# A decoder layer's gate and up projections: seven products of quarter blocks in three of four FFN executions

### What is the reference?

```python
def swiglu(x, w_gate, w_up, w_down):
    return (jax.nn.silu(x @ w_gate) * (x @ w_up)) @ w_down      # 2048 -> 5632 -> 2048

h = layer_norm(ALPHA * h + 0.5 * swiglu(h, ffa_gate, ffa_up, ffa_down), ln_a_g, ln_a_b)
z = h @ w_in + b_in                                             # 2048 -> 5120
... # chunked spatial gating of one part, gated short convolution of the other
h = layer_norm(ALPHA * h + mix @ w_out + b_out, ln_m_g, ln_m_b)
h = layer_norm(ALPHA * h + 0.5 * swiglu(h, ffc_gate, ffc_up, ffc_down), ln_c_g, ln_c_b)
```

### What does the change do?

Three of the four FFN executions (all but the first) form gate and up with the Winograd form of Strassen's scheme. A panel is 256 weight columns by 2,048 input features and is multiplied with all 1,024 tokens. It is seen as 2 x 2 blocks: halves of the contraction (features 0 to 1023, 1024 to 2047), of the columns (128 each) and of the tokens (512 each). Eight products of 8 matmuls become seven. Four sums of weight blocks are made by VectorE for each panel (three in new space behind the panel, one in place); four sums of activation blocks are made by VectorE once for each FFN execution. ScalarE copies a partial sum from one PSUM bank to another, where TensorE goes on accumulating with `start=False`. VectorE adds the fifth product, which ScalarE has copied to SBUF, to two of the results. The first two of the 22 column blocks of each such execution stay in the standard form, as does the whole first FFN.

With this go other changes of layout: all gate and up panels have 256 columns; the hidden groups are (4, 4, 4, 4, 3, 3) blocks of 256 columns in the three executions, (6, 6, 6, 4) in the first; the ring has 43,008 bytes for each partition, not 49,152, which is three panels with their sums; the mixer's 512-column panels are loaded in two parts; the seven products rotate through all 8 PSUM banks, five for each panel.

```diff
-GROUPS = (2, 3, 3, 3)
-RING = 49152
-NSEM = 6
+NPR = F // 256
+GROUPS = {True: (6, 6, 6, 4), False: (4, 4, 4, 4, 3, 3)}
+STD = 2
+RAW = KD * 256 * 2
+EXT = 3 * 8 * 128 * 2
+RING = 3 * (RAW + EXT)
+NSEM = 8
...
+    def pe_eight(self, ps, fresh, lhs, rhs):
+
+        for k in range(8):
+            i = self.nc.tensor.matmul(ps[:, 0:512], lhs(k), rhs(k), start=(fresh and k == 0), stop=(k == 7),
+                                      skip_group_check=True)
+        return i
+
+    def pe_seven(self, P, w, q, kind):
...
+        i = self.pe_eight(A, True, lambda k: raw[:, k, 0:128], lambda k: self.act[:, k, c0:c0 + 512])
+        i.then_inc(self.s_acc, self.mark("acc", ("P1",) + key))
...
+        pe.wait_ge(self.s_dve, self.at("S1", *key))
...
+        i = self.pe_eight(E, True, lambda k: sums[:, 0, k, :], lambda k: self.tsum(0, k))
+        i.then_inc(self.s_acc, self.mark("acc", ("P5",) + key))
+
+        pe.wait_ge(self.s_act, self.at("cAB", *key))
+        pe.wait_ge(self.s_dve, self.at("S2", *key))
...
+        i = self.pe_eight(B, False, lambda k: sums[:, 1, k, :], lambda k: self.tsum(1, k))
+        i.then_inc(self.s_acc, self.mark("acc", ("P6",) + key))
+
+        i = self.pe_eight(A, False, lambda k: raw[:, 8 + k, 0:128], lambda k: self.act[:, 8 + k, c0:c0 + 512])
+        i.then_inc(self.s_acc, self.mark("acc", ("P2",) + key))
+
+        pe.wait_ge(self.s_act, self.at("cBC", *key))
+        pe.wait_ge(self.s_dve, self.at("S3", *key))
...
+        i = self.pe_eight(B, False, lambda k: raw[:, k, 128:256], lambda k: self.act[:, k, c1:c1 + 512])
+        i.then_inc(self.s_acc, self.mark("acc", ("P7",) + key))
+
+        pe.wait_ge(self.s_dve, self.at("S4", *key))
+        i = self.pe_eight(C, False, lambda k: sums[:, 2, k, :], lambda k: self.act[:, 8 + k, c1:c1 + 512])
+        i.then_inc(self.s_acc, self.mark("acc", ("P3",) + key))
+
+        pe.wait_ge(self.s_act, self.at("cBD", *key))
...
+        i = self.pe_eight(D, False, lambda k: raw[:, 8 + k, 128:256], lambda k: self.tsum(2, k))
+        i.then_inc(self.s_acc, self.mark("acc", ("P4",) + key, ("panel_used", pn)))
...
+    def act_seed(self, src, dst, name, key, made):
...
+        act.wait_ge(self.s_acc, self.at(made, *key))
...
+        act.activation(out=ps(dst), in_=ps(src), func=AF.Copy).then_inc(self.s_act, self.amark(name, *key))
+
+    def act_seven(self, P, w, q, kind, late):
...
+        self.act_seed("A", "B", "cAB", key, "P1")
+        act.wait_ge(self.s_acc, self.at("P5", *key))
...
+            act.wait_ge(self.s_dve, self.at("C12", P, w, q - 1, "u") if gate else self.at("C12", *gkey))
+        act.activation(out=self.mt(0), in_=self.ps[self.bank_of[("E",) + key]][:, 0:512],
+                       func=AF.Copy).then_inc(self.s_act, self.amark("e5", *key))
+        self.act_seed("B", "C", "cBC", key, "P6")
+        if gate:
...
+            self.act_silu_of(P, w, q, 0, 0, self.ps[self.bank_of[("A",) + key]][:, 0:512])
+        self.act_seed("B", "D", "cBD", key, "P7")
...
+    def dve_s(self, P, w, q, kind):
...
+        dve.wait_ge(self.s_pan[pn % NSEM], 16 * (pn // NSEM + 1))
+        dve.tensor_tensor(out=sums[:, 0], in0=a21, in1=a22, op=ALU.add).then_inc(self.s_dve, self.dmark("S1", *key))
+        dve.tensor_tensor(out=a21, in0=a11, in1=a21, op=ALU.subtract).then_inc(self.s_dve, self.dmark("S3", *key))
+        dve.wait_ge(self.s_dve, self.at("S1", *key))
+        dve.tensor_tensor(out=sums[:, 1], in0=sums[:, 0], in1=a11, op=ALU.subtract).then_inc(self.s_dve, self.dmark("S2", *key))
+        dve.wait_ge(self.s_dve, self.at("S2", *key))
+        dve.tensor_tensor(out=sums[:, 2], in0=a12, in1=sums[:, 1], op=ALU.subtract).then_inc(self.s_dve, self.dmark("S4", *key))
+
+    def dve_seven(self, P, w, q, kind, after):
...
+        if after:
+            self.dve_s(P, w, *after)
+        if up:
+            dve.wait_ge(self.s_acc, self.at("P2", *key))
+            self.dve_hid_of(P, w, q, 0, 0, ps("A"))
+        c22 = self.mt(1) if up else self.sg(P, w, 1, 1, 512)
+        dve.wait_ge(self.s_acc, self.at("P7", *key))
+        dve.wait_ge(self.s_act, self.at("cBD", *key))
+        dve.tensor_tensor(out=c22, in0=ps("B"), in1=self.mt(0), op=ALU.add).then_inc(self.s_dve, self.dmark("C22", *key))
...
```

More of the change, by code:

```diff
@@ L55, with plain, groups, group_of @@
 ACC0 = H0 + 2 * W * 4
-assert NB0 + 4 * 512 * 2 <= WORK and ACC0 + 2 * TP * 4 <= WORK
+assert SG_FIRST + 6 * 342 * 4 <= M0 and SG0 + 8192 <= T0 and T0 + 3 * 8192 <= M0
+assert NB0 + 4 * 512 * 2 <= M0 and ACC0 + 2 * TP * 4 <= M0 and M0 + 5 * 2048 <= WORK
 def subs(P, w):
     return THREE if (P, w) == (0, "a") else TWO
+def plain(P, w):
+    return (P, w) == (0, "a")
+def groups(P, w):
+    k = plain(P, w)
+    return tuple(zip(FIRST[k], GROUPS[k]))
+def group_of(P, w, q):
+    return max(i for i, f in enumerate(FIRST[plain(P, w)]) if f <= q)
 class Prog:
@@ L191, in add_panel, with keep_together @@
             self.panels[i]["last"] = False
-        view = self.ring[:, lo // 2:hi // 2].rearrange("p (k n) -> p k n", k=kk)
-        self.panels.append(dict(key=key, src=src, view=view, lo=lo, hi=hi, last=True, before=before))
-        self.panel_no[key] = n
+        mid = hi - ext
+        view = self.ring[:, lo // 2:mid // 2].rearrange("p (k n) -> p k n", k=kk)
+        sums = self.ring[:, mid // 2:hi // 2].rearrange("p (i k n) -> p i k n", i=3, k=8) if ext else None
+        self.panels.append(dict(key=key, src=src, view=view, sums=sums, lo=lo, hi=hi, last=True, before=before))
+        assert sum(p["last"] for p in self.panels) <= NSEM
+        self.panel_no[key] = n
+    def keep_together(self, size):
+        at, spans = self.ring_at, []
+        for _ in range(4):
+            at = 0 if at + size > RING else at
+            spans.append((at, at + size))
+            at += size
+        if any(a[0] < b[1] and b[0] < a[1] for i, a in enumerate(spans) for b in spans[:i]):
+            self.ring_at = 0
     def lay_panels(self):
@@ L293, in take_bank, with take_wide @@
         return self.ps[b], before
+    def take_wide(self, name, sem, *evicted):
+        b = self.nwide % 8
+        self.nwide += 1
+        self.after_wide = True
+        before = self.freed.get(b)
+        self.freed[b] = (sem,) + evicted
+        self.bank_of[name] = b
+        return before
     def pe_panel(self, key, first):
@@ L337, in pe_gate_up @@
         pn, view = self.pe_panel((P, w, kind, j), si == 0)
-        for mm in range(4):
+        for mm in range(2):
             if kind == "g":
@@ L360, in pe_down @@
         c, n = subs(P, w)[si]
-        kk = 4 * GROUPS[g]
+        first, npair = groups(P, w)[g]
+        kk = 2 * npair
         pn, view = self.pe_panel((P, w, "d", g, cg), si == 0)
@@ L426, in pe_mixer @@
             c, n = TWO[s]
-            pn, view = self.pe_panel((P, "U", p), s == 0)
             for hh in range(4):
+                pn, view = self.pe_panel((P, "U", p, hh // 2), s == 0 and hh % 2 == 0)
                 name = ("u_ps", P, p, s, hh)
@@ L441, in pe_mixer @@
                     self.pe_mix(P, *last)
-            pn, view = self.pe_panel((P, "V", p), s == 0)
+            pv = [self.panel_no[P, "V", p, i] for i in range(2)]
             if (P, p, s) == (0, 0, 0):
@@ L594, in act_ffn @@
     def act_ffn(self, P, w, late):
         ns = len(subs(P, w))
-        for g, npair in enumerate(GROUPS):
-            for j in range(FIRST[g], FIRST[g] + npair):
+        if plain(P, w):
+            for q in range(NPR):
                 for si in range(ns):
[L599 to L608, removed]
+                    for mm in range(2):
+                        self.act_silu(P, w, q, si, mm)
+        else:
+            self.act_ln_head(*late)
+            for si in range(ns):
+                for q in range(STD):
+                    for mm in range(2):
+                        if si == 0:
+                            self.act_ln(*late, 4 * q + 2 * mm)
+                            self.act_ln(*late, 4 * q + 2 * mm + 1)
+                        self.act_silu(P, w, q, si, mm)
+                if si == 0:
+                    for cc in range(8, KD):
+                        self.act_ln(*late, cc)
+            for q in range(STD, NPR):
+                self.act_seven(P, w, q, "g", late)
+                self.act_seven(P, w, q, "u", late)
@@ L609, in act_ffn @@
         for si in range(ns):
             c, n = subs(P, w)[si]
+            last = ("down", P, w, len(groups(P, w)) - 1, si)
             for cc in range(KD):
-                self.act_stat(P, w, si, cc, c, n, "down", P, w, LASTG, si, cc)
+                self.act_stat(P, w, si, cc, c, n, *last, cc)
                 if si and cc == 1:
@@ new lines, in dve_hid_of, with dve_t @@
+    def dve_hid_of(self, P, w, q, si, mm, src):
+        dve = self.nc.vector
+        c, n = TWO[si]
+        k = 2 * (q - groups(P, w)[group_of(P, w, q)][0]) + mm
+        dve.wait_ge(self.s_act, self.at("silu", P, w, q, si, mm))
```

(72 more changed lines are left out.)

222 lines of the change are left out of this document (164 added, 58 removed).

### What does the profiler show before the change?

How to read it: one execution, slowest core, us unless ns; L and a number is a source line. 1 busy time by engine, 2 the same in 40 slices (tenths; PEclk the granted TensorE clock), 3 DMA queues, 4 the chain that set the end, 5 groups by cost and what they waited for, 6 DMA issues and landing times.

```text
span 4749.8 us, 58502 instructions; the slowest of 8 cores (4739.5 to 4749.8 us)
## 1 busy us (share of the span) xinstructions
PE 4585.3 (97%) x23428; PEld 2288.9 (48%) x23428; DVE 1256.1 (26%) x2103; ACT 734.3 (15%) x1182; POOL 223.8 (5%) x217
## 2 busy tenths in 40 slices
PE   7999999999999999999999999999999999999996
PEld 4666666644544444444444444444444344444442
DVE  1212121364343211111332111114543621111115
ACT  0000101341033000000420000004300600000015
POOL 1000000000000000000000000000000000000000
PEclk9999999999999999999999999999999999999998
DMA  9745455364625445455694453544365345354541
GB/s 145 131 72 87 70 76 79 47 87 65 80 45 80 71 66 92 64 80 80 100 211 72 74 86 62 90 71 63 54 90 71 54 73 85 56 89 71 89 71 71
DMA packets 385303, 382.41 MB, mean 81 GB/s; under 512 B 3729, under 2 KB 372497, under 8 KB 385042
## 3 DMA queue, kind: packets, MB, share of 16 engines
q0 software_dynamic: 365776, 343.95, 48.4%
q1 hardware_dynamic: 19266, 34.72, 2.4%
HBM read 705.82 MB, written 16.78 MB: 152 GB/s over the span
## 4 chain that ended last, share of the span: by engine, by line
PE 92%; DVE 4%; issue 2%; ACT 1%; DMA 1%; another core or an unknown queue 0%; DVEq 0%; POOL 0%; ACTq 0%; POOLq 0%
PE ps L353 50%; PE ps L372 25%; PE ps L514 4%; PE ps L470 4%; PE ps L485 2%; PE ps L450 2%; PE ps L436 1%; PE ps L331 1%; DVE res L744 1%; DMA ring<-wu_a 1%; PE ps L328 1%; DVE rs L732 1%; DVE work L878 1%; DVE res L747 0%; DVE res L741 0%
## 5 line engine op out<-in xcount | busy, mean ns | idle before, releaser
L353 PE MATMUL ps<-act,ring 128*128 128x512 bf16 (+1 forms) x12672 | 2452.2, 356 | 51.3 <-DMA ring<-wg_a 34.3
L353 PEld LDWEIGHTS ps<-act,ring 128*128 128x128 bf16 x12672 | 1237.6, 98 | 1263.5 <-issue 70.3
L372 PE MATMUL ps<-work,ring 128*128 128x512 bf16 (+1 forms) x6336 | 1254.8, 357 | 1.8 <-DVE res L771 1.8
L372 PEld LDWEIGHTS ps<-work,ring 128*128 128x128 bf16 x6336 | 620.5, 98 | 610.6 <-issue 16.2
L756 DVE SCALAR_TENSOR_TENSOR work<-work,ps 128x512 bf16<-128x512 f32 (+1 forms) x396 | 249.0, 629 | 2134.8 <-PE ps L353 2134.8
L591 ACT ACTIVATE work<-ps 128x512 f32<-128x512 f32 (+1 forms) x396 | 217.7, 550 | 2916.7 <-PE ps L353 2916.6
L768 DVE TENSOR_TENSOR res<-ps,res 128x512 f32<-128x512 f32 (+1 forms) x432 | 273.4, 633 | 692.4 <-PE ps L372 640.7
L514 PE MATMUL ps<-work,ring 128*128 128x512 bf16 x1024 | 235.0, 383 | 0.0
L470 PE MATMUL ps<-act,ring 128*128 128x342 bf16 (+1 forms) x1280 | 226.8, 339 | 4.2 <-ACT work L654 4.2
L470 PEld LDWEIGHTS ps<-act,ring 128*128 128x128 bf16 x1280 | 125.3, 98 | 104.3 <-issue 6.4
L514 PEld LDWEIGHTS ps<-work,ring 128*128 128x128 bf16 x1024 | 100.2, 98 | 114.8 <-issue 5.1
(11 more groups left out here) (78 smaller groups left out, 1236.2 us busy)
## 6 DMA issues: line engine op xcount, KB each, us to landing
ring<-wg_a POOLq DMA_DIRECT2D x22, 2048.0 KB, 16.8
ring<-wu_a POOLq DMA_DIRECT2D x22, 2048.0 KB, 16.7
ring<-wg_c POOLq DMA_DIRECT2D x22, 2048.0 KB, 14.8
ring<-wu_c POOLq DMA_DIRECT2D x22, 2048.0 KB, 14.9
ring<-wd_a POOLq DMA_DIRECT2D x24, 1536.0 KB, 13.6
ring<-wd_c POOLq DMA_DIRECT2D x24, 1536.0 KB, 11.4
ring<-w_in POOLq DMA_DIRECT2D x24, 1024.0 KB, 9.5
ring<-w_in POOLq DMA_DIRECT2D x8, 2048.0 KB, 17.3
```

What stands on the lines that cost most here:

```text
L353: i = pe.matmul(ps[:, 0:n], view[:, k, mm * 128:(mm + 1) * 128], self.act[:, k, c:c + n], start=(k == 0), stop=(k == KD - 1))
L372: i = pe.matmul(ps[:, 0:n], view[:, k, c4 * 128:(c4 + 1) * 128], self.hid(k, c, n), start=(k == 0), stop=(k == kk - 1))
```

### How long did it take before?

| | |
|---|---|
| median of 3 runs | 4753.52 us |
| lowest, highest | 4752.26, 5070.16 us |
| the profiled execution's own time | 4750.84 us |
| its span (slowest core) | 4749.8 us |
| spans of the 8 cores | 4739.5 to 4749.8 us |
| TensorE busy | 4585.3 us, 97% |
| VectorE busy | 1256.1 us, 26% |
| ScalarE busy | 734.3 us, 15% |
| GpSimd queue, share of the 16 DMA engines | 48.4% |
| share of the chain that ended last, TensorE | 92% |

### Faster or slower?

The edit saved 1.9% of the run time.

Against the kernel before, the changed kernel takes 0.9805 of the time, 95% interval 0.9785 to 0.9824: about 93 us less, 4659 us (median of its 10 runs 4659.29, lowest 4649.14). The ratio stands at the 2% mark, with an interval on both sides of it. Runs in which one die took over 1% longer at a lower clock are left out of every ratio and list of runs here, so the plain median of the kernel before in these runs, 4807.98 us, is not used.

The account below looks back on a forecast made before the run. The prediction took TensorE to bound the kernel where the change acts, busy 100.00 us of 100. From 4753 us it took 206 us of removed matmuls and added 60 us given back: 4608 us, 8 times in 10 between 4565 and 4672.

Parts of the forecast that it names:

- what is given back: New waits: some 50 us in last down groups, FFN starts and changes back to seven products, plus 10 us for start-up and banks.
- Matmuls taken out: In three FFN executions' gate and up, 960 matmuls removed at 215 ns, 206 us, all on the path.
- The last down group: Second token half, 6 steps not 12: ScalarE's 2.2 us per output block outlasts TensorE's 1.7 us; about 25 us lost.
- The start: Start-up of the kernel, priced only together with more bank changes: 10 us in all.
- Inside the seven-product stretches: First panels wait for ring space and VectorE, some 4 us x 3; 15 changes back from down, about 1 us each.
- the strongest way to the other side: VectorE's sums await late panels ahead of evictions, delaying all 120 panels: 2 us each gives 4850 us; over 2% slower: 0.04.
- A PSUM copy: In seven-product panels, a ScalarE copy, sized by the SiLU at 550 ns, fits under a 1.7 us product.
- VectorE's sums: Per gate-up pair, eight weight sums of 1024 elements, each at most twice the 652 ns of a 512-element operation.

### Why was the prediction wrong in its size?

The forecast was 4608 us: 206 us of matmuls taken out, 60 us given back. The measured time is 4659 us. It lies in the range of 4565 to 4672, but the gain is 93 us and not 145, and the result sits at the 2% mark, where a gain of over 2% had been given 0.83. The cause of the gain is the one forecast. The term that failed is what is given back: 112 us and not 60, above all in the last down stretches.

- **Matmuls taken out: right.** The trace has 960 fewer, worth 205 us at full pace. A kernel with the changed layout but the standard eight products took 4830.0, 4832.8 and 4852.3 us, 1.0184 of the time of the kernel before (1.0143 to 1.0226); with seven products it is 0.9805. So the seven products bring 172 to 180 us, and everything else about the change costs 80 to 87.
- **The last down group: the step that failed most.** I had 25 us for it, from the second token half of three FFNs, where three ScalarE operations for each output block (2.2 us) would take longer than TensorE's eight matmuls (1.7 us). The excess over pure matmul time in the four last down stretches rose by 43 us. The predicted pace is there: 2.10 us for each block in the timeline. But the second halves, the turn between the halves included, rose by 16 us only. 18 us lie in the first token halves of the three FFNs, which the sum had at nothing. ScalarE is busy 4.99 us of 8 there, so it is not its pace. For each block VectorE's addition, ScalarE's copy and its square follow one another, 2.35 us from the block's last matmul, and with 6 contraction steps TensorE has only 1.72 us of other work beside them. This reading fits the rows and was not tested by itself. The last 9 us are in the first FFN, whose last group went from 12 to 8 contraction steps and which I left out. With the three FFNs' groups turned round, so that the last has 8 steps and not 6, the excess of their last down stretches fell from 67 to 46 us, 11 of these 21 us in the first token halves, and the kernel took 0.9731 (0.9703 to 0.9759). I had VectorE at about 2 us for each block, where the two rows named for it give 1.3 us; the trace has three operations, 0.69 + 0.74 + 0.69 us, and VectorE is about as full as ScalarE in the second half, so which of the two sets the pace there is open.
- **The start: 10 us in the forecast with everything else, 25 us measured in the first FFN on the slowest core.** It had no term of its own: each piece has half the work, but each panel also half the bytes. What failed is the order: the second block's weights are queued ahead of the second activation piece, and TensorE idled 21.3 us for that piece with those weights in the ring. Over the window from 50 to 70 us, most of which is this wait, the granted clock was 0.50, which is 1.2 GHz, and the 64 matmuls of 342 columns behind it took 11.5 us, where one column per cycle of 2.4 GHz makes 9.1. With two blocks taken together for each piece 11 to 12 us of the stretch came back. What is left are waits for transfers; with the first weights in 512-column panels they moved to another panel and did not shrink.
- **Inside the seven-product stretches: 27 us in the forecast, 32 us as a mean of the cores, 35 us on the slowest.** The sums do wait for late panels in VectorE's program, and evictions wait behind them, as the strongest way to the other side had it; but VectorE stands at a late panel 43 times in 120, most of them soon after a change of groups, and not at every one. Without the weight sums the kernel took 0.9763 (0.9732 to 0.9795), 20 us less, and the mean excess here was 65 us for 85. With the standard eight products in the same layout it was 62 (four cores), and 54 in the kernel before: another 8 us or so come with the layout and not with the seven products. A PSUM copy takes 582 ns and is hidden under a product, as forecast.
- **Slowest core against median core: not in the forecast.** In the profile before, the cores lay within 10 us; now the late panels hit some cores and not others, with spans from 4619.0 to 4649.2 us, and the metric takes the slowest. The waits for the PSUM copies are 9.3 us on core 0 (span 4623.1 us) and 17.0 us on core 7.
- **VectorE's sums were overpriced, which cost nothing.** I took up to 1304 ns for 1,024 elements; it is 687 ns, for 692 ns of a 512-element fp32 `tensor_tensor` from SBUF. The Trainium skill ("VectorE: DVE Perf Modes", section "The perf-mode tier table") has bf16 `tensor_tensor` from SBUF at twice the rate of fp32, and the trace agrees.

The main cause of the measured outcome: 205 us of matmuls are gone, and 112 us are given back, where the forecast had 60. 80 to 87 of these come with the layout, as the kernel with eight products shows: on a core of it 81 us longer than the slowest one before, 25 us lie in the first FFN ahead of its last down products, 41 in the last down stretches and 16 in the other FFNs' gate and up stretches, where panels come late on some cores. The other 25 to 33 us come with the seven products, about 20 of them through the weight sums on VectorE, as the kernel without sums shows.

### What carries over to other kernels?

When a change takes work out of the bound engine, list every stretch whose granularity it also changes, the untouched executions too, and for each compare the new work of the bound engine for one step with two things: the work of each engine beside it, and the length of the chain of dependent operations that it must wait for. Here the second was missed; the last group's size was worth 21 us, and one line put it back. Price a wait of the matmul engine at more than its length where the trace shows a lower clock beside it, as here, where 64 matmuls behind a wait of 21.3 us took 2.4 us more than at full clock. Where a metric takes the slowest of several cores, a new wait for shared transfers costs what it costs the unluckiest core.

### What did the hardware show that I had not expected?

- The same 343.96 MB of the GpSimd queue (343.95 before) took 57.0% of the DMA engines' time and not 48.4%, in 556,112 packets and not 365,776, from panels half as wide. The Trainium skill ("DMA: Bandwidth & Descriptors", section "Why small descriptors are slow (HBM only)") puts a fixed cost of about 3 cycles on each packet beside 1 cycle for 32 bytes, and works this out for 256 bytes. An estimate by it for the whole queue, with these bytes and packets, is a busy time longer by 1.05 (1.09 for the part whose packets went from 1,024 to 512 bytes). The measured busy time rose by 1.15 (57.0% of 4649 us for 48.4% of 4750 us). The direction agrees, the size is larger. At the start the wider panels still gained nothing.
- A 1,024 KB gate or up panel of 256 columns landed in 9.8 to 13.2 us (medians by weight), the 2,048 KB one of 512 columns before in 14.8 to 16.8 us: half the bytes took 0.66 to 0.79 of the time.
- One change of the start cut a wait of 23.8 us by 17 us and gained 12 us; the next one, made on top of it and of the turned groups, moved a wait of 4.6 us to another transfer and gained nothing.
